# Expert weights in transfers of 256 KB, with a semaphore per unit, in place of halves of 512 KB

**Trace summary.** How to read it: one execution, slowest core, us unless ns; L and a number is a source line. 1 busy time by engine, 2 the same in 40 slices (tenths; PEclk the granted TensorE clock), 3 DMA queues, 4 the chain that set the end, 5 groups by cost and what they waited for, 6 DMA issues and landing times. The chain is left out here.

```text
span 1631.2 us, 23591 instructions
## 1 busy us (share of the span) xinstructions
PE 1459.5 (89%) x7686; PEld 1174.5 (72%) x7686; DVE 1020.9 (63%) x1444; ACT 881.3 (54%) x1395; POOL 643.3 (39%) x501
## 2 busy tenths in 40 slices
PE   7999999999579999999399999999993999999960
PEld 6877887877268877777387878878752888777750
DVE  1326322452879999999462442225358899999957
ACT  6623444332267888877354343433233778877742
POOL 5536355452213332222274544526532243322313
PEclk9999999999879999999699999999995999999985
DMA  6323233231579999997642232313335999999937
GB/s 212 84 58 92 69 95 91 62 94 43 227 265 362 378 373 374 358 370 279 227 128 73 71 102 79 98 49 85 101 121 204 344 366 366 369 371 382 368 130 305
DMA packets 139761, 335.32 MB, mean 206 GB/s; under 512 B 28176, under 2 KB 61232, under 8 KB 131504
## 3 DMA queue, kind: packets, MB, share of 16 engines
q1 hardware_dynamic: 118960, 294.56, 52.3%
q0 software_dynamic: 19008, 33.60, 5.5%
q10 hardware_dynamic: 1728, 6.29, 1.0%
HBM read 323.88 MB, written 46.14 MB: 227 GB/s over the span
## 5 line engine op out<-in xcount | busy, mean ns | idle before, releaser
L375 POOL TENSOR_TENSOR w_lo<-w_raw,w_hi 128x512 fp32r<-128x512 f32 (+3 forms) x288 | 354.8, 1249 | 370.2 <-ACT w_hi L610 370.2
L1531 DVE TENSOR_TENSOR gu_lo<-R_gu,gu_hi 128x1024 fp32r<-128x1024 f32 x256 | 298.7, 1219 | 20.1 <-ACT gu_hi L1469 20.1
L1469 ACT ACTIVATE gu_hi<-R_gu 128x1024 fp32r<-128x1024 f32 x256 | 253.5, 1054 | 81.9 <-DMA R_gu<-in_w_up_dram 46.3
L610 ACT ACTIVATE w_hi<-w_raw 128x512 fp32r<-128x512 f32 (+3 forms) x288 | 154.9, 558 | 198.8 <-PE bank L591 170.9
L1402 POOL DMA_INDIRECT XB<-h_rows,idx_in x68 | 107.5, 1581 | 285.8 <-PE bank L1590 259.2
L1600 PE MATMUL bank<-gu_hi,xT_hi 128*128 128x512 f32 x512 | 207.9, 406 | 12.1 <-DVE xT_lo L1537 11.9
L1602 PE MATMUL bank<-gu_hi,xT_lo 128*128 128x512 f32 x512 | 201.6, 394 | 0.0
L1601 PE MATMUL bank<-gu_lo,xT_hi 128*128 128x512 f32 x512 | 201.1, 393 | 0.0
L591 PE MATMUL bank<-w_hi,hT_hi 128*128 128x512 f32 (+2 forms) x512 | 179.2, 350 | 2.1 <-DVE hT_lo L757 2.1
L591 PE MATMUL bank<-w_lo,hT_hi 128*128 128x512 f32 (+2 forms) x512 | 172.9, 338 | 0.0
L591 PE MATMUL bank<-w_hi,hT_lo 128*128 128x512 f32 (+2 forms) x512 | 172.8, 337 | 0.0
(11 more groups left out here) (238 smaller groups left out, 2727.1 us busy)
## 6 DMA issues: line engine op xcount, KB each, us to landing
R_gu<-in_w_gate_dram SPq DMA_DIRECT2D x128, 512.0 KB, 6.3
R_gu<-in_w_up_dram SPq DMA_DIRECT2D x128, 512.0 KB, 14.9
R_dn<-in_w_down_dram SPq DMA_DIRECT2D x64, 1024.0 KB, 14.1
w_raw<-in_w_in_dram SPq DMA_DIRECT2D x96, 256.0 KB, 2.7
w_raw<-in_w_out_dram SPq DMA_DIRECT2D x64, 256.0 KB, 2.7
w_raw<-in_w_in_dram SPq DMA_DIRECT2D x64, 192.0 KB, 2.5
YT<-y_rows SPq DMA_DIRECT2D x20, 512.0 KB, 10.6
h_rows<-Hr SPq DMA_DIRECT2D x16, 512.0 KB, 3.6
```

The source lines that it names most:

```text
L375: g.tensor_tensor(w_lo[:, n % SPLIT, 0:ncols], raw, hi.bitcast(F32), ALU.subtract).then_inc(w_lo_ready, 1)
L610: a(w_hi[:, n % SPLIT, 0:ncols], w_raw[:, n % RAW, 0:ncols], ACT.Copy).then_inc(w_hi_ready, 1)
L1469: a(hi, raw, ACT.Copy).then_inc(unit_hi[u], 1)
L1531: v.tensor_tensor(lo, raw, hi.bitcast(F32), ALU.subtract).then_inc(unit_lo[u], 1)
```

**Old kernel.**

| | before |
|---|---|
| median of 3 runs | 1633.2 us (1632.68 to 1637.58) |
| the profiled execution's own time | 1632.96 us |
| its span in the trace | 1631.2 us |
| TensorE matmul busy | 1459.5 us (89%) |
| VectorE busy | 1020.9 us (63%) |
| ScalarE busy | 881.3 us (54%) |
| DMA traffic over the span | 335.32 MB in 139761 packets, mean 206 GB/s |
| gate and up loads | 128 each, 512.0 KB; median 6.3 us (gate) and 14.9 us (up) to landing |
| down loads | 64, 1024.0 KB; median 14.1 us to landing |

**Reference program.**

```python
D_MODEL, SEQ, DEPTH = 1024, 1024, 2
N_EXPERTS, TOP_K, D_EXPERT, MOE_BLOCK = 32, 2, 256, 128

def hier_moe(x2d, ...):                 # routing: top-1 group, then top-2 experts in it
    ...                                 # tokens are sorted by expert, padded to blocks of 128
    xb = x_pad[slot_tok].reshape(NB, MOE_BLOCK, D)

    def expert_block(args):
        xblk, e = args
        h = jax.nn.silu(xblk @ w_gate[e]) * (xblk @ w_up[e])
        return h @ w_down[e]

    yb = lax.map(expert_block, (xb, block_exp)).reshape(P, D)
    y = jax.ops.segment_sum(yb * slot_w[:, None].astype(yb.dtype), slot_tok, num_segments=T + 1)
    return y[:T]
```

**Patch.**

`load_gu` issues eight transfers for a block (a gate and an up transfer for each of four units), in place of four. Each covers two of the eight k tiles, 256 KB, and in device memory a run of 2 KB for each partition in place of 4 KB. Each unit has a semaphore of its own in each slot. The sync engine waits for one unit's low part before it issues that unit's pair, in place of two units' low parts; ScalarE waits for the unit's own pair.

```diff
-        LK = KT // 2
+        KU = 2
+        GU_UNITS = KT // KU
...
-                gu_loaded = [[take_sem(ctx, f"gu_loaded{s}_{h}") for h in range(2)] for s in range(2)]
+                gu_loaded = [[take_sem(ctx, f"gu_loaded{s}_{u}") for u in range(GU_UNITS)] for s in range(2)]
...
-                    for h in range(2):
+                    for u in range(GU_UNITS):
+                        ks = slice(u * KU, (u + 1) * KU)
                         if wait:
-                            wait(h)
+                            wait(u)
                         for m, w in enumerate((w_gate, w_up)):
-                            sp.dma_start(R_gu[s][:, m, h * LK:(h + 1) * LK],
-                                         w.rearrange("l e (p k) f -> (l e) p k f", k=KT)
-                                         [bass.ds(e, 1), :, h * LK:(h + 1) * LK].rearrange("a p k f -> (a p) k f")
-                                         ).then_inc(gu_loaded[s][h], 16)
+                            sp.dma_start(R_gu[s][:, m, ks], w.rearrange("l e (p k) f -> (l e) p k f", k=KT)
+                                         [bass.ds(e, 1), :, ks].rearrange("a p k f -> (a p) k f")
+                                         ).then_inc(gu_loaded[s][u], 16)
...
-                            def split(h):
-                                for u in range(h * LK // KU, (h + 1) * LK // KU):
-                                    sp.wait_ge(unit_lo[u], b + 3)
+                            def split(u):
+                                sp.wait_ge(unit_lo[u], b + 3)
...
-                                act.wait_ge(gu_loaded[s][u * KU // LK], 32 * nth_in_slot)
+                                act.wait_ge(gu_loaded[s][u], 32 * nth_in_slot)
```

More of the change, by code:

```diff
@@ L1313, in experts @@
                 local = lambda name, shape, dt=F32: sb(name, shape, dt, ctx)
-                KU = 2
-                GU_UNITS, DM = KT // KU, DX // P
+                DM = DX // P
                 UNITS = GU_UNITS + DM
```

**Outcome.** Run time went up by 2.0%.

| | before | after |
|---|---|---|
| median | 1633.6 us (1632.68 to 1637.58, 4 runs) | 1665.2 us (1662.63 to 1670.47, 4 runs) |
| span of the profiled run | 1631.2 us | 1663.2 us |
| DMA packets over the span | 139761 | 176626 |
| their bytes | 335.32 MB | 335.35 MB |

The kernel became slower by 31.6 us: ratio 1.0195, 95% interval 1.0178 to 1.0211.

What follows compares the result with a forecast made beforehand. The prediction took DMA throughput to bound most expert-stage blocks, with VectorE and TensorE close behind. It added half of 18 us of extra packet work, 9 us, to 1633 us, giving 1642 us, range 1620 to 1662 us.

Steps and rivals of the forecast that it cites:

- DMA throughput holds the stage, with VectorE and TensorE close behind: Expert stages: DMA throughput limits most blocks; DMA busy share 0.99, TensorE busy 39.30 and VectorE 38.09 of 40 us.
- an earlier start of single units shortens nothing: Expert stages: if throughput is the limit, starting one unit earlier shifts the loop's phase and shortens nothing per block.
- the way to the other side: Expert stages: latency of the second half's landing holds the loop; 18 us gained, 1615 us; chance of over 0.3% faster 0.26.
- The number of packets: Gate and up loads: runs of 2 KB for 4 KB add 1024 packets a block, 64 for each of 16 engines.
- The price of a packet: From fully loaded packets at the kernel's start: 6 ns independent of size, so 0.4 us more DMA work a block.
- The line through the lightly loaded mixer and the expert stage: Alternative packet price from 88 ns for 1547 bytes and 188 ns for 4361: 35 ns, set aside because it includes waiting.
- half of it shows, 9 us: Expert stages: of 18 us added DMA work over some 45 blocks that DMA holds, half counts, 9 us.
- something besides packets slows the stage: Expert stage runs at 370 GB/s, the start at 410; something besides packets slows it and may hide part of the cost.
- "1633 + 9": Whole kernel: time before plus 9 us of added DMA work gives 1642 us; chance of over 0.3% slower 0.47.

**Why the prediction was wrong.**

The main cause: the expert stages are held by the work of the DMA engines, and the change made that work longer for the same bytes. It did so in two ways. The gate and up loads came in packets of 2 KB in place of 4 KB, each with 9 ns that don't depend on its size: with four transfers as before and runs of 2 KB the kernel took 1644.2 us, 8.8 us more than the kernel before beside it (1635.4 us). And each transfer took 2 KB and skipped 6 KB of device memory, which held up 6.5% of the packets: with each transfer one unbroken block of device memory, the gathered rows transposed in the same order and nothing else altered, the changed kernel took 1646.1 us in place of 1665.2, 19 us less. Together the two make 28 of the 31.6 us; what is left is within the spread of the run with unbroken blocks (1643.5 to 1653.2 us).

- That DMA throughput holds the stage, with VectorE and TensorE close behind: right. With half of the down weights left out, the kernel takes 1622.8 us with the transfers of before and 1622.1 us with those of after. The rate fell from 370 to 346 GB/s between 600 and 640 us while the engines' busy share stayed at 0.98 or more.
- That an earlier start of single units shortens nothing: right. With the eight transfers and the waits put back to halves the kernel took 1663.0 us, the changed kernel's time within the intervals. Between 480 and 740 us ScalarE waited 22.4 us for the up weights in the kernel before, 36.9 us with eight transfers and waits for halves, and 29.3 us in the changed kernel: the finer waits take some of it back, and no time comes of it.
- That the finer waits could give 18 us if latency held the loop, the way to the other side: it fell with the same two runs.
- The number of packets was miscounted: the prediction had 1024 more for a block, 64 for each of the 16 engines. A block has four transfers of 128 packets of 4 KB before and eight of 128 packets of 2 KB after, so 512 more and not 1024, and 32 for each engine.
- The price of a packet was set at 6 ns and is 9 ns. The two errors nearly cancel: 32 packets and 4 completions of 9 ns are 0.32 us a block, where I had 0.4 us. That is luck. (The line through the lightly loaded mixer and the expert stage, which the prediction set aside, gives 33 ns and not 35.)
- That half of it shows, 9 us: the number is right as the price of shorter packets, which alone cost 8.8 us, but partly by luck, as it rests on the two errors above and on a half that was a guess. Runs of 1 KB in four transfers cost 32 us where 96 packets of 9 ns in 64 blocks make 55 us.
- That something besides packets slows the stage (370 GB/s where the start of the kernel has 410) and may hide part of the cost: the reading was right, the use of it wrong. For the sync engine's loads it is held-up packets: a packet of 4 KB takes 159 ns as a rule in both stretches, but 159.6 ns in the mean from 4 to 8 us and 171.3 ns in the expert stage. The change made this part grow.
- The step that failed is the sum itself, "1633 + 9": it priced a transfer by the number and length of its packets and took the place of the bytes in device memory for indifferent. The changed pattern, 2 KB of each 8 KB, cost 19 us for which the sum had no term, and with it the time, 1665.2 us, left the range at the top, 1662 us. Without the pattern it was 1646.1 us, 4 us above the forecast. No rival of the prediction lay on the slow side.

How the pattern costs is shown only as far as this: it is on the memory side, it is seen as held-up packets, those that take over 1.3 times the usual time (6.5 to 8.1% of those of 2 KB, against 2.8 to 3.5% in three other kernels with packets of that size), and it needs no more packets or transfers. An estimate from these records fits: the mean packet of 2 KB took 95.7 ns, and 90.1 ns with unbroken blocks, so the 64 packets of a block on each engine take 0.36 us more, 23 us in 64 blocks, where 19 us were measured. It isn't skipping as such. The kernel before takes 4 KB and skips 4 KB; with its transfers cut into even and odd partitions one transfer takes 4 KB in each 16 KB, and the kernel took 1629.9 us; with two runs of 2 KB in each second 8 KB it took 1647.4 us. Why just single runs of 2 KB in each 8 KB are held up more no run shows. The Trainium skill, "DMA: Bandwidth & Descriptors", section "Latency and other measured facts", tells of copies that slow down when the rows of a tile lie a large power of two apart, and takes crowded channels for the cause without having verified it. At a pitch of 512 KiB it has 207 GB/s. The pitch here is 8 KB and the loss 19 us (346 GB/s in place of 352 with unbroken blocks from 600 to 640 us, and 337 in place of 351 from 640 to 680 us), so this case shows a milder loss at a pitch far smaller. Whether it is the same effect no run shows.

**What to carry to other kernels.**

Where DMA engines are busy all the time, don't expect finer transfers with finer semaphores to give anything back, because the wait that they split is for throughput (here 1665.2 us with waits for units and 1663.0 us with waits for halves); look at the busy share and the rate first, and count packets, not transfers. When a load must be cut, cut it so that a packet keeps its length (eight transfers with packets of 4 KB took 1629.9 us) or at least so that each piece is an unbroken block in device memory (1646.1 us in place of 1665.2, both with packets of 2 KB): with a matrix whose contraction rows may be dealt to partitions in any order, that is a free choice as long as the other operand is transposed in the same order. And never cut by half the partitions without a look at the usual packet.

**What the runs showed of the hardware.**

- A packet of the sync engine's queue takes 9 ns and 75 ns for each 2 KB when nothing holds it up: 9, 46, 84, 159 and 309 ns for 4 bytes, 1, 2, 4 and 8 KB. The mean of a stretch can't be used to price it, even under light load: in the mixer, from 160 to 300 us, it is 88 ns for 1547 bytes, where these two terms give 66 ns and the rest is hold-ups.
- Transfers over partitions 0 to 63 and 64 to 127 in turn ran at 224 GB/s, with 288 ns for the usual packet of 4 KB; over even and odd partitions in turn they ran at 375 GB/s, with 159 ns (both rates from 600 to 640 us). The kernel took 2022.0 us with the one and 1629.9 us with the other.
- Reading 2 KB and skipping 6 KB in each of 128 rows held up 6.5% of the packets of the gate and up loads; reading the same number of bytes in packets of the same length from one unbroken block held up 2.8%.
- Where the DMA engines were behind, single issues of the sync engine got stuck: up to 4.4 us in the changed kernel, where the usual issue of a gate load took 0.33 us in the kernel before. The run with unbroken blocks still had issues of 3.7 us and was 19 us faster, so such issues tell that the engines are behind, and not why.
